# Second attention (forget-gate attention): the values' product with swapped operands, outputs by feature on two column halves, reciprocal sums turned to rows

### What does this kernel compute?

```python
def fox_mixer(hn, w_in, b_f, g_qn, g_kn, w_o):
    ...
    q = rms_norm(q, g_qn)
    k = rms_norm(k, g_kn)
    o = block_causal_attention(q, k, v, decay)
    return o.reshape(b, s, hd) @ w_o

def block_causal_attention(q, k, v, decay=None):
        ...
        logits = jnp.einsum('bqhd,bkhd->bhqk', qi, k).astype(jnp.float32) * scale
        logits = logits + c_qi[:, :, :, None] - c_k[:, :, None, :]
        ...
        probs = jax.nn.softmax(logits, axis=-1)
        return jnp.einsum('bhqk,bkhd->bqhd', probs.astype(v.dtype), v)
```

### What was edited?

The product with the values takes the values as weights (128 keys x 64 features) and the turned probabilities as moving data. The two heads of a pair write to output partitions 0 to 63 and 64 to 127, so the result stands by feature already. A pair has four such matmuls (two of 256 moving columns, two of 128) in place of six of 64. The turns of `hn` go. The reciprocal sums are now made by VectorE for a whole 128x256 tile, `rinw`, each sum repeated for its head's 64 features; TensorE turns that tile into bank 3 before the values' product, ScalarE copies it to SBUF (`of(j)`), VectorE multiplies the product by it in place, ScalarE rounds it to `oh`, and VectorE takes the rest from SBUF. The last `even` step and its turn go too.

```diff
--- before.py
+++ after.py
@@ -130,7 +130,6 @@
 MLA_KV, MLA_Q = (4, 7), (5, 6, 8, 9)
 MLA_KV_FILL, MLA_Q_FILL = (2, 6), (4, 5, 8, 9)
 FOX_CHUNKS = [0, 2, 4, 1, 3, 5]
-FOX_TURN = {j + 3: j for j in range(PAIRS)}
 FOX_AT = {(7, 0): 0, (8, 0): 1, (8, 1): 2, (10, 0): 3, (10, 1): 4, (12, 0): 5, (12, 1): 6}
 FOX_REST = 7
 FOX_BLOCKS = ((0, 0), (1, 1), (1, 0))
@@ -145,16 +144,6 @@
 def fox_group(n):
 
     return 0 if n == 0 else 1 + 2 * n
-
-
-def probs_at(j):
-
-    return j + max(0, j - 1)
-
-
-def turned_at(e):
-
-    return min(e - 1, PAIRS) + e - 3
 
 
 def build(nc, I, out):
@@ -272,6 +261,7 @@
         sqf = x("sqf", [P, 2, NT, 512], offset=8 * 1024 * 5 + 16 * 1024 - 8 * 1024 + 11 * 1024)
         crows = x("crows", [NT * H, P])
         flT = x("flT", [H, S])
+        rinw = x("rinw", [P, 2, NT, 2, HD])
         x = region()
         qkv = x("qkv", [P, 2, 3, NT, 512])
         zh = x("zh", [P, DK, S], F32R)
@@ -372,6 +362,7 @@
         decay_out = sem("decay_out")
         decay_in = sem("decay_in")
         fox_exp = sem("fox_exp")
+        ol_done = sem("ol_done")
         const_ready = sem("const_ready")
         table_out = sem("table_out")
         table_wide = sem("table_wide")
@@ -579,6 +570,10 @@
 
         TURN_AT = {"n1": 4}
         FIRST_SILU = {"f0": 0, "f1": 1, "f2": 2, "f3": 3}
+        def of(j):
+
+            return hn[:, j // 4, (j % 4) * S:(j % 4 + 1) * S]
+
         OH = {"mla": 0, "fox": 4, "b2": 4 + PAIRS}
 
 
@@ -1048,22 +1043,23 @@
                     if j % (PAIRS // 2) == 0:
                         pe.wait_ge(acc_read[fill % 2], acc_reads(fill))
                     pe.wait_ge(m_read[2], hr[2] + 2 * j + 1)
-                    pe.wait_ge(m_read[3], hr[3] + probs_at(j) + 1)
+                    pe.wait_ge(m_read[3], hr[3] + 2 * j + 1)
+
+                    pe.wait_ge(rin_done, H + j + 1)
+                    for t in range(NT):
+                        mm = turn(3, slice(t * P, (t + 1) * P), rinw[:, j % 2, t, :, :].rearrange("p l d -> p (l d)"))
+                    mm.then_inc(m_ready[3], 1)
+
                     for lane in range(2):
-                        v = vf[:, :, (2 * j + lane) * HD:(2 * j + lane + 1) * HD]
-                        for t, blocks in enumerate((((0, 0),), ((1, 1), (2, 0)))):
-                            for n, (col, kt) in enumerate(blocks):
-                                mm = pe.matmul(M[:, 2, t * P + lane * HD:t * P + (lane + 1) * HD],
-                                               pTf[:, lane, col * P:(col + 1) * P], v[:, kt, :],
-                                               start=n == 0, stop=n == len(blocks) - 1)
+                        rows, d = slice(lane * HD, (lane + 1) * HD), (2 * j + lane) * HD
+                        pe.matmul(M[rows, 2, 0:S], vf[:, 0, d:d + HD],
+                                  pTf[:, lane, :].rearrange("p (n q) -> p n q", n=3)[:, 0:3:2, :],
+                                  start=True, stop=False)
+                    for lane in range(2):
+                        rows, d = slice(lane * HD, (lane + 1) * HD), (2 * j + lane) * HD
+                        mm = pe.matmul(M[rows, 2, P:S], vf[:, 1, d:d + HD], pTf[:, lane, P:2 * P],
+                                       start=False, stop=True)
                     mm.then_inc(m_ready[2], 1)
-                if i in FOX_TURN:
-                    j = FOX_TURN[i]
-                    open_m(3, hr[3] + turned_at(i))
-                    pe.wait_ge(m_read[2], hr[2] + 2 * j + 2)
-                    for t in range(NT):
-                        mm = turn(3, slice(t * P, (t + 1) * P), hn[:, t, j * P:(j + 1) * P])
-                    mm.then_inc(m_ready[3], 1)
 
             def odd(i):
 
@@ -1085,7 +1081,7 @@
                 if 0 <= j < PAIRS:
                     for lane in range(2):
                         pe.wait_ge(fox_exp, 2 * j + lane + 1)
-                        open_m(2 + lane, hr[2 + lane] + (2 * j, probs_at(j))[lane])
+                        open_m(2 + lane, hr[2 + lane] + 2 * j)
                         for n in range(3):
                             mm = turn(2 + lane, slice(n * P, (n + 1) * P), prf[:, j % 2, lane, n * P:(n + 1) * P])
                         mm.then_inc(m_ready[2 + lane], 1)
@@ -1152,7 +1148,7 @@
                 s = (g + 13 + j // 2) % RING
                 if t == 0:
                     wait_group(g + 13 + j // 2)
-                    pe.wait_ge(m_read[3], hr[3] + turned_at(j + 3) + 1)
+                    pe.wait_ge(ol_done, j + 1)
                 for n in range(2):
                     if j == 0:
                         open_tile(q + 7 + n, t)
@@ -1168,7 +1164,6 @@
                 (odd if n % 2 else even)(n // 2)
                 if n >= 8:
                     o_rows((n - 8) // 2, (n - 8) % 2)
-            even(PAIRS + 2)
             o_rows(6, 0)
             o_rows(7, 0)
             o_rows(5, 1)
@@ -1688,16 +1683,20 @@
                 if i < PAIRS:
                     act.wait_ge(m_ready[0], hf[0] + 2 * i + 1)
                     act.activation(qTf[:, :], M[:, 0, 0:S], ACT.Copy, scale=headg[:, 2:3]).then_inc(m_read[0], 1)
-                if i in FOX_TURN:
-                    j = FOX_TURN[i]
-                    act.wait_ge(m_ready[3], hf[3] + turned_at(i) + 1)
-                    act.activation(oh[:, j, :], M[:, 3, 0:S], ACT.Copy).then_inc(oh_done, 1)
+                if 0 <= i - 2 < PAIRS:
+                    j = i - 2
+                    act.wait_ge(m_ready[3], hf[3] + 2 * j + 2)
+                    act.activation(of(j), M[:, 3, 0:S], ACT.Copy).then_inc(m_read[3], 1)
 
             def odd(i):
 
+                if 0 <= i - 2 < PAIRS:
+                    j = i - 2
+                    act.wait_ge(m_read[2], hr[2] + 2 * j + 2)
+                    act.activation(oh[:, j, :], of(j), ACT.Copy).then_inc(oh_done, 1)
                 j = i - 1
                 if 0 <= j < PAIRS:
-                    act.wait_ge(m_ready[3], hf[3] + probs_at(j) + 1)
+                    act.wait_ge(m_ready[3], hf[3] + 2 * j + 1)
                     act.activation(pTf[:, 1, :], M[:, 3, 0:3 * P], ACT.Copy).then_inc(m_read[3], 1)
                 if i < PAIRS:
                     for lane in range(2):
@@ -1746,7 +1745,7 @@
 
                             act.wait_ge(acc_read[q % 2], acc_reads(q - 2))
                         act.activation(qf[:, t, 0:512], acc(q, t), ACT.Copy).then_inc(acc_read[q % 2], 1)
-            for n in range(FOX_REST, 2 * PAIRS + 5):
+            for n in range(FOX_REST, 2 * PAIRS + 4):
                 (odd if n % 2 else even)(n // 2)
                 if n in FOX_SPLITS:
                     split_to(g + 16 + FOX_SPLITS.index(n))
@@ -2363,22 +2362,18 @@
                 j = i - 2
                 if 0 <= j < PAIRS:
                     dve.wait_ge(m_ready[2], hf[2] + 2 * j + 2)
-                    dve.wait_ge(rin_done, H + j + 1)
-                    dve.tensor_tensor(hn[:, :, j * P:(j + 1) * P].rearrange("p t (l d) -> p t l d", l=2),
-                                      M[:, 2, 0:2 * P].rearrange("p (t l d) -> p t l d", t=NT, l=2),
-                                      rin[:, :, 2 * j:2 * j + 2].unsqueeze(3).to_broadcast([P, NT, 2, HD]),
-                                      ALU.mult).then_inc(m_read[2], 1)
-                if i in FOX_TURN:
-                    j = FOX_TURN[i]
+                    dve.wait_ge(m_read[3], hr[3] + 2 * j + 2)
+                    dve.tensor_tensor(of(j), M[:, 2, 0:S], of(j), ALU.mult).then_inc(m_read[2], 1)
+
+            def odd(i):
+
+                if 0 <= i - 2 < PAIRS:
+                    j = i - 2
                     dve.wait_ge(oh_done, OH["fox"] + j + 1)
-                    dve.tensor_tensor(ol[:, j, :], M[:, 3, 0:S], oh[:, j, :].bitcast(F32), ALU.subtract)\
-                       .then_inc(m_read[3], 1)
-
-            def odd(i):
-
+                    dve.tensor_tensor(ol[:, j, :], of(j), oh[:, j, :].bitcast(F32), ALU.subtract).then_inc(ol_done, 1)
                 if i < PAIRS:
                     if i >= 2:
-                        dve.wait_ge(m_ready[3], hf[3] + probs_at(i - 2) + 1)
+                        dve.wait_ge(m_ready[3], hf[3] + 2 * i - 4 + 1)
                     if i == 0:
                         dve.wait_ge(decay_in, 16 * NT)
                     for lane in range(2):
@@ -2398,7 +2393,9 @@
                     dve.wait_ge(m_ready[2], hf[2] + 2 * j + 1)
                     dve.tensor_copy(pTf[:, 0, :], M[:, 2, 0:3 * P]).then_inc(m_read[2], 1)
                     dve.wait_ge(fox_exp, 2 * j + 2)
-                    dve.reciprocal(rin[:, :, 2 * j:2 * j + 2], rs[:, :, 2 * j:2 * j + 2]).then_inc(rin_done, 1)
+                    dve.reciprocal(rinw[:, j % 2, :, :, :],
+                                   rs[:, :, 2 * j:2 * j + 2].unsqueeze(3).to_broadcast([P, NT, 2, HD]))\
+                       .then_inc(rin_done, 1)
                 part_at(2 * i + 1)
 
             def attend(at):
```

### What did one profiled run look like?

How to read it: one execution, slowest core, us unless ns; L and a number is a source line. 1 busy time by engine, 2 the same in 40 slices (tenths; PEclk the granted TensorE clock), 3 DMA queues, 4 the chain that set the end, 5 groups by cost and what they waited for, 6 DMA issues and landing times.

```text
span 1343.4 us, 17534 instructions
## 1 busy us (share of the span) xinstructions
PE 1323.8 (99%) x6514; PEld 1091.8 (81%) x6514; DVE 789.7 (59%) x1014; ACT 674.0 (50%) x948; POOL 147.9 (11%) x208
## 2 busy tenths in 40 slices
PE   9999999899999999999999999999999999999997
PEld 6888788788888887888888788888888788888886
DVE  6655448885555546655554576655554656564664
ACT  7444427655444426644535556544443546457442
POOL 2000003712000000000000330100000042110500
PEclk9999999999999999999999999999999999999999
DMA  9665545235665654566554743466564487444541
GB/s 303 211 187 187 188 153 171 90 105 183 200 187 188 218 190 146 167 187 188 188 190 136 247 162 115 133 187 188 187 219 157 157 251 241 151 151 150 186 164 32
DMA packets 148782, 236.46 MB, mean 176 GB/s; under 512 B 10087, under 2 KB 103447, under 8 KB 148208
## 3 DMA queue, kind: packets, MB, share of 16 engines
q1 hardware_dynamic: 143600, 222.26, 51.4%
q0 software_dynamic: 4736, 12.96, 3.3%
q10 hardware_dynamic: 384, 0.41, 0.1%
HBM read 233.43 MB, written 4.51 MB: 177 GB/s over the span
## 4 chain that ended last, share of the span: by engine, by line
PE 89%; DVE 5%; ACT 3%; issue 1%; POOL 0%; POOLq 0%; DVEq 0%; ACTq 0%
PE acc L611 20%; PE acc L613 20%; PE acc L612 20%; PE acc L644 7%; PE acc L645 7%; PE acc L648 7%; PE misc L686 5%; DVE wl L1886 1%; ACT wh L1397 1%; PE misc L1056 1%; ACT xh L1441 1%; PE misc L1224 1%; PE misc L1243 1%; PE misc L1247 1%; DVE pT L2229 1%
## 5 line engine op out<-in xcount | busy, mean ns | idle before, releaser
L1886 DVE TENSOR_TENSOR wl<-raw,wh 128x2048 fp32r<-128x2048 f32 (+2 forms) x203 | 458.6, 2267 | 270.0 <-ACT wh L1397 269.9
L1397 ACT ACTIVATE wh<-raw 128x2048 fp32r<-128x2048 f32 (+2 forms) x207 | 388.6, 1888 | 140.6 <-PE acc L648 124.7
L611 PE MATMUL acc<-wh,xh 128*128 128x512 f32 (+1 forms) x832 | 328.8, 395 | 1.9 <-DVE xl L1930 0.8
L613 PE MATMUL acc<-wh,xl 128*128 128x512 f32 (+1 forms) x832 | 323.2, 388 | 0.0
L612 PE MATMUL acc<-wl,xh 128*128 128x512 f32 (+1 forms) x832 | 322.6, 388 | 0.0
L611 PEld LDWEIGHTS acc<-wh,xh 128*128 128x128 f32 x832 | 156.3, 188 | 35.4 <-DVE wl L1879 2.9
L613 PEld LDWEIGHTS acc<-wh,xl 128*128 128x128 f32 x832 | 156.2, 188 | 32.7
L612 PEld LDWEIGHTS acc<-wl,xh 128*128 128x128 f32 x832 | 156.4, 188 | 30.0
L644 PE MATMUL acc<-wh,ah 128*128 128x512 f32 x320 | 125.7, 393 | 0.0
L645 PE MATMUL acc<-wl,ah 128*128 128x512 f32 x320 | 124.6, 389 | 0.0
L611 PE MATMUL acc<-wh,zh 128*128 128x512 f32 x272 | 108.4, 398 | 0.5 <-DVE zl L1930 0.5
(11 more groups left out here) (355 smaller groups left out, 1675.2 us busy)
## 6 DMA issues: line engine op xcount, KB each, us to landing
raw<-in_ffn_w_in_dram SPq DMA_DIRECT2D x172, 512.0 KB, 4.8
raw<-in_ffn_w_out_dram SPq DMA_DIRECT2D x88, 512.0 KB, 4.5
raw<-in_w_in_dram SPq DMA_DIRECT2D x64, 512.0 KB, 4.8
raw<-in_fox_w_in_dram SPq DMA_DIRECT2D x24, 512.0 KB, 4.5
raw<-in_ple_w_gate_dram SPq DMA_DIRECT2D x16, 512.0 KB, 4.1
raw<-in_mla_w_o_dram SPq DMA_DIRECT2D x8, 512.0 KB, 4.0
raw<-in_fox_w_o_dram SPq DMA_DIRECT2D x8, 512.0 KB, 4.7
raw<-in_w_out_dram SPq DMA_DIRECT2D x8, 512.0 KB, 4.5
```

Source lines behind the costliest of these rows:

```text
L611: pe.matmul(dst, hi, rhs_h, start=first, stop=False)
L613: return pe.matmul(dst, lo, rhs_h, start=False, stop=last)
L1397: act.activation(wh[:, s, 0:n], raw[:, s, 0:n], ACT.Copy).then_inc(hi_done, 1)
L1886: dve.tensor_tensor(wl[:, s, 0:n], raw[:, s, 0:n], wh[:, s, 0:n].bitcast(F32), ALU.subtract)\
```

### How fast was the old version?

| | before |
|---|---|
| time, median of 3 | 1345.44 us (1345.37 to 1347.21) |
| the profiled execution, its own time | 1345.16 us |
| its span | 1343.4 us |
| TensorE matmul busy, whole span | 1323.8 us (99%) |
| VectorE busy, ScalarE busy, whole span | 789.7 us (59%), 674.0 us (50%) |
| stretch 806 to 830 us, 24 us inside the pairs' loop: TensorE, VectorE, ScalarE busy | 23.79, 17.59, 17.58 us |
| granted TensorE clock in that stretch | 1.00 of 2.4 GHz |

### What was predicted before the run?

TensorE was taken as the limit in the loop over pairs. Waits of 9 us plus 0.5 for VectorE's load less 4 gained made +5.5 us: 1351.0 us predicted, between 1347.5 and 1355.0.

### Did it help?

Slower: a run takes 0.54% more time than it did.

| | before | changed |
|---|---|---|
| time, median of 5 | 1345.88 us | 1353.67 us (1352.80 to 1353.96) |
| ratio, 95% interval | | 1.0054 [1.0039, 1.0069] |
| span of the profiled execution | 1343.4 us | 1351.0 us |

The kernel became 7.8 us slower. (The before column is the median of five executions, the three given further up among them.) TensorE's busy time over the whole span hardly moved, 1323.8 to 1323.4 us: the time went into waits.

What follows compares the result with a forecast made beforehand.

Steps and rivals of the forecast that it cites:

- The reciprocal's cost: On VectorE, per pair: the reciprocal grows from 4 to 256 elements per partition, 7 ns an element, about 1.9 us.
- The direct wait: TensorE, turning the reciprocals ahead of the values' product, waits about 1.4 us in three pairs; 9 us over all pairs.
- What TensorE gains: In the values' product: twelve instructions' 1.29 us fall to an estimated 0.75, a gain of 0.5 us a pair, 4 in all.
- the turns cancelling: On TensorE, per pair: two turns of the wide reciprocals replace two of the outputs, at no net cost.
- The overlap of the column halves: In the values' product: the two heads' matmuls may overlap on column halves, as the logits' twelve do on row halves in 0.87 us.
- the first pairs: The first two pairs, spread between projections: little was counted for them in waits.
- VectorE's load: On VectorE: 1.8 us more in a period of 6.6 adds perhaps half a us to the kernel.
- The last pairs: Before the turn of the sums: two pairs with less TensorE work ahead wait about 1.9 us, the last about 0.9.

### Why the kernel became slower, and where the forecast was right and wrong

The main cause, measured: VectorE took the reciprocals for a whole 128x256 tile, 1.74 us a pair where four sums' took 0.17, and TensorE had to turn that tile ahead of the values' product. With the reciprocal of the four sums and a copy over the tile, and the change otherwise whole, the kernel took 1343.86 us: 9.8 us less than the changed kernel's 1353.67, and 1.7 less than the kernel before timed beside it (1345.58). This kernel is called the one with the cheap reciprocal below.

- **The reciprocal's cost.** It was worked out as 7 ns an element from shapes of 2, 4 and 16 elements, 1.9 us for 256. It measured 1.74 us, about 6.2 ns an element beyond the two-element one ((1742 - 154) / 254). Right, a little high. The Trainium skill, "VectorE: DVE Perf Modes", section "First, the fixed hardware budget", says that a reciprocal runs as an iterative divide with a repeat count of 8 on the first slices of the pipe. The trace agrees in kind: the same 256 elements copied took 0.29 us, a sixth.
- **The direct wait.** About 1.4 us was forecast for each pair inside the loop. In its three periods TensorE's matmuls stood idle 1.00, 1.00 and 1.29 us. The wait cost somewhat more than that: with the cheap reciprocal the first two periods were 1.19 and 1.20 us shorter, as the weight loads had paused for 1.20. So the forecast was 0.2 too large in those two.
- **What TensorE gains.** Forecast was 0.5 us a pair, 4 us in all: 1.29 us for the values' product falling to 0.75, the turns cancelling. Weight loads in the kernel before, then in the one with the cheap reciprocal:

```profile
822.17 0.26 PEld L686 LDWEIGHTS misc<-ident,hn 128*128 128x128 f32 x2
...
822.40 0.19 PEld L611 LDWEIGHTS acc<-wh,oh 128*128 128x128 f32 x1
```

```profile
813.89 0.25 PEld L682 LDWEIGHTS misc<-ident,rinw 128*128 128x128 f32 x2
...
814.30 0.20 PEld L1056 LDWEIGHTS misc<-pTf,vf 128*64 128x64 f32 x4 [0.17 <-issue]
...
815.11 0.19 PEld L607 LDWEIGHTS acc<-wh,oh 128*128 128x128 f32 x1 [0.17 <-issue]
```

  From its first load to the next instruction's, the product took 0.81 us (814.30 to 815.11), close to the 0.75. But the turns do not cancel: the turn of the sums took 0.41 us (813.89 to 814.30), that of the outputs 0.23. So the loop's period fell from 6.64 to 6.34 us, a gain of 0.3 and not 0.5. Inside the loop the two errors cancel: +0.9 us a pair was forecast, and the first two periods went from 6.64 and 6.63 to 7.53 and 7.54.
- **The overlap of the column halves.** It was taken over from the logits' row halves. It is real: with both heads on one half the period grew by 0.64 us and the kernel by 5.8. The Trainium skill, "TensorE: Matmul & The Clock Gate", section "Part 3: Packing small matmuls — row/col tiling", says that small matmuls at separate tile positions of the array, by columns too, run concurrently. The trace agrees: doing without it about doubled the matmuls' busy time, from 8.3 to 16.0 us over the eight pairs.
- **A step that failed: the first pairs.** These were forecast to gain 0.5 us each, with little paid. Between the first logits and the fourth the changed kernel took 34.90 us (771.09 to 805.99) and the one before 34.00 (770.52 to 804.52): 0.9 us lost, not 1.0 gained. With the cheap reciprocal it was 33.46 us, so the gain itself was 0.54 there, and the wide reciprocal cost 1.44. The timeline of the changed kernel shows where:

```profile
801.57 1.74 DVE L2396 RECIPROCAL rinw<-rs 128x256 f32<-128x256 f32 x1
...
803.23 2.23 DVE L1885 TENSOR_TENSOR wl<-raw,wh 128x2048 fp32r<-128x2048 f32 x1
...
805.38 0.47 DVE L2360 TENSOR_SCALAR kTf<-misc,headg 128x256 f32<-128x256 f32 x1
...
805.99 0.38 PE L1071 MATMUL misc<-causal,nidentb 128*128 128x256 bf16 x2 [1.11 <-DVE kTf L2360]
```

The reciprocal does not hold up the turn of the sums here. It pushes VectorE's weight split, and behind that the copy of the turned keys, for which the logits wait 1.11 us. That is VectorE's load acting through its program order. The kernel before with nothing but the wide reciprocal, which TensorE never waits for by name, lost 0.8 us at the same place, and 2.2 us in all.

- **The last pairs.** A wait of 1.9 and of 0.9 us less the gain, +1.8 in all, was forecast; from the last logits to the first turn of the next norm the time went from 16.80 to 18.63 us, +1.83. The total is right, the split differs: TensorE waited 1.43 and 0.82 us for the sums, and the gain, read from the kernel with the cheap reciprocal, was 0.43 us in place of 1.0. The chain of waits of the changed kernel goes here through ScalarE's weight split:

```profile
842.01 1.91 ACT wh L1392
843.91 0.31 ACT oh L1696
844.25 0.43 DVE ol L2373
844.67 0.47 DVE pTf L2394
845.14 1.67 DVE rinw L2396
846.94 0.41 PE misc L681 x2
```

ScalarE splits before it rounds, VectorE waits for that, and only then come the copy of the probabilities and the reciprocal. With the cheap reciprocal ScalarE and VectorE have the same order there, and this stretch takes 16.37 us, less than before.

- **The sum, by stage.** From the first logits (770.52 before, 771.09 changed; the pairs' work begins here and not at 783 us, as said further up) to that turn (847.34, 855.03) the changed kernel lost 7.12 us: 0.90 up to the fourth logits, 1.40 to the fifth (7.51 us against 6.11), 0.89, 0.91 and 1.19 in the three periods, and 1.83 at the end. Forecast were -1 with 0.5 for VectorE's load, +1.4, +2.7 and +1.8, 5.4 in all; 1.4 of the 1.7 us between the two lie in the first pairs, the load counted with them. Another 0.57 us between the two profiles lies ahead of the changed work. In the four experiments' profiles, whose work ahead of it is the same, the first logits begin between 770.42 and 771.46 us, so this part is spread between executions.
- **The sum, by term, and the term that missed most.** The same stretch took 76.82 us before, 83.94 changed and 75.24 with the cheap reciprocal. So all that the change does apart from the wide reciprocal gained 1.6 us where 4 were forecast: the gain was taken eight times at its full size. It was 0.54 up to the fourth logits; up to the fifth 0.28 were lost, where TensorE waited 0.53 for the copied tile and 0.24 for VectorE to be done with the logits; it was 0.89 in the three periods and 0.43 at the end. The wide reciprocal cost 8.7 us where 9.5 were forecast: 7.3 in the stages in which TensorE waits for it, for a forecast of 9, and 1.4 in the first pairs through VectorE's order, where 0.5 was set down for its load. That the total came so near (+5.5 forecast, +7.8 measured) is thus partly luck: the waits were forecast 1.7 us too large and the gain 2.4 too large, and these two errors work against each other.
- **Direct wait or load.** With the wide reciprocal put into the kernel before, VectorE was busy 6.59 us of a loop period, which stayed at 6.63: the load alone slowed none of these periods. Moving the turn of the sums behind the projection's piece took away its wait, but the three periods took 22.72 us together (22.90 in the changed kernel, 19.91 before), and the kernel took 1350.86 us, 5.3 over before. In one of them VectorE, 6.59 us busy, waited 0.69 for ScalarE and so filled 7.28 of 7.29 us; in another it was busy for only 5.70 of 7.99 us and waited for ScalarE's copy and rounding, which the move had made later. So the loss doesn't go with the direct wait alone; how much of what stays is VectorE's load and how much that move is not shown. Only the cheaper reciprocal removed it all.

### What carries over to other kernels?

Take reciprocals on the smallest shape and spread the results by a copy or a broadcast operand: an operation whose cost per element is several times a copy's must not get its operand widened first. When an operation off the bottleneck engine grows, follow everything behind it in that engine's program order, in every part of the stage, and look for what the bottleneck waits for there; counting only its direct user missed 1.4 us here in the first pairs. Values as weights on two column halves are a gain here only with the overlap: a pair has twice the moving columns of before, and its product takes 0.81 us with the overlap, 1.44 (817.16 to 818.60) without it, and 1.29 in the kernel before. Check too what the change puts in place of what it removes: the turn of the sums is dearer by 0.18 us a pair than the turn that it replaces.

### What did the runs show of the hardware that was not expected?

- VectorE at 6.59 of 6.63 us busy cost TensorE nothing in that period, in the kernel before with the wide reciprocal. In the kernel with the late turn, the same 6.59 us with one wait of 0.69 for ScalarE made a period of 7.29.
- A reciprocal of 256 elements per partition took 1742 ns, a copy with the same repeated input 294.
- Between the turned sums and the values' product, and again before the projection, TensorE's weight loads came with a gap of 0.17 us each. Together they are 0.34 us a pair, as much as the gain that was left; that they cost TensorE their full length no run shows.
- When TensorE's matmuls stood idle for 1.00 us ahead of the turned sums, its weight loads paused for 1.20, and the period was 1.19 us longer than without the wait.
